# Five layer norms worked in two halves of the tokens

### What does this kernel compute?

```python
def layer_norm_2(x, g, b):
    xf = x.astype(jnp.float32)
    mu = jnp.mean(xf, -1, keepdims=True)
    var = jnp.mean(jnp.square(xf - mu), -1, keepdims=True)
    return ((xf - mu) * lax.rsqrt(var + NORM_EPS) * g + b).astype(x.dtype)

x = layer_norm_2(DEEPNORM_ALPHA * x + m, ln1_g[i], ln1_b[i])
x = layer_norm_2(DEEPNORM_ALPHA * x + conv_ffn(x, ...), ln2_g[i], ln2_b[i])
```

### Which lines change?

The five norms 1 to 5 are computed for tokens 0 to 255 and then for tokens 256 to 511. The last output tiles before a norm (the last one of a feed-forward network, the last two of a mixer's output projection) are multiplied half by half, and the sums and the spreading of the first half stand between the products of the second. `three_with_norm` takes the first half of all eight normed tiles, with the second half's sums and spreading among them, and then the second half. Squares go to two PSUM banks and not to four places in SBUF. The low part of the normed tiles goes from VectorE to GpSimd; the low part of the fourth weight chunk after a norm goes from GpSimd to VectorE, behind the norm. The factor on the residual is applied when the next residual is added. `keep_busy` is gone, and the output leaves in 16 halves of tiles. Some chunks get other slots.

```diff
     def three_with_norm(c, i):
 
         blocks = []
-        for k in range(KD):
-            PE.wait_ge(S.ln_hi, 8 * i + k + 1)
-            for m in range(3):
-                if k == 0:
+        for h in range(2 if i else 1):
+            cols = half(h) if i else slice(0, T)
+            count = halves_before(i) + KD * h if i else 0
+            behind = 1 if i and h == 0 else 0
+            def highs(m, k):
+                if h == 0 and k == 0:
                     blocks.append(chunk(c + m))
+                    if i and i % 2 == 0 and m == 0:
+                        PE.wait_ge(S.six_sum, sixes_before(i) + 2)
                 for part in blocks[m]:
-                    PE.matmul(ps[:, m, :], part[:, k, :], AH[:, k, :], start=(k == 0 and part is blocks[m][0]),
-                              stop=False, skip_group_check=True)
-            PE.wait_ge(S.ln_lo, 8 * i + k + 1)
-            for m in range(3):
-                ins = PE.matmul(ps[:, m, :], blocks[m][0][:, k, :], AL[:, k, :], start=False, stop=(k == KD - 1),
+                    PE.matmul(ps[:, m, cols], part[:, k, :], AH[:, k, cols],
+                              start=(h == 0 and k == 0 and part is blocks[m][0]), stop=False, skip_group_check=True)
+            def lows(m, k):
+                last = k == KD - 1 and (h == 1 or not i)
+                ins = PE.matmul(ps[:, m, cols], blocks[m][0][:, k, :], AL[:, k, cols], start=False, stop=last,
                                 skip_group_check=True)
-                if k == KD - 1:
+                if last:
                     ins.then_inc(S.w_used, 1)
+            for k in range(KD):
+                PE.wait_ge(S.ln_hi, count + k + 1)
+                highs(0, k)
+                highs(1, k)
+                if k >= behind:
+                    highs(2, k - behind)
+                PE.wait_ge(S.ln_lo, count + k + 1)
+                lows(0, k)
+                lows(1, k)
+                if k >= behind:
+                    lows(2, k - behind)
+                if i and h == 0:
+                    if k == SUMS_AFTER:
+                        half_sums(i, 1)
+                    elif k == ROWS_AFTER:
+                        half_rows(i, 1)
+            if behind:
+                highs(2, KD - 1)
+                lows(2, KD - 1)
...
+    def half_columns(slot, data, h, start):
+        for q in range(2 * h, 2 * h + 2):
+            at = 16 * h + 4 * slot + q
+            ins = PE.matmul(ps[:, 7, at:at + 1], data[:, q * P:(q + 1) * P], B.mean_w[:, 0:1],
+                            start=(start and q == 0), stop=False, skip_group_check=True)
+        return ins
+    def half_sums(i, h):
+        PE.wait_ge(S.y_sum, 2 * (i - 1) + h + 1)
+        half_columns(1, B.x_sum, h, h == 0)
+        PE.wait_ge(S.sq_added, adds_before(i) + nth_tile(i, 7, h))
+        half_columns(0, B.sq_sum, h, False).then_inc(S.ln_turned, 1)
+        PE.matmul(ps[:, SHIFT_BANKS[h], half(h)], B.mean_w[:, :], B.x_sum[:, half(h)],
+                  start=True, stop=True).then_inc(S.ln_shift, 1)
+    def half_rows(i, h):
+        PE.wait_ge(S.ln_power, 2 * i + h)
+        for q in range(2 * h, 2 * h + 2):
+            ins = PE.matmul(ps[:, ROW_BANKS[h], q * P:(q + 1) * P], B.stat[:, 1, q:q + 1].broadcast_to([P, P]),
                             B.ident[:, :], start=True, stop=True, skip_group_check=True)
         ins.then_inc(S.ln_rstd, 1)
...
-    def keep_busy(c, n):
-        high, _ = B.weights(c)
-        for _ in range(n):
-            PE.matmul(ps[:, 2, :], high[:, 0:P], high[:, 0:T], start=True, stop=True)
-    def norm(i):
-        follows = AFTER_NORM[i]
-        if follows is not None:
-            c = FIRST_CHUNK[follows]
-            chunk(c)
-            PE.wait_ge(S.x_ready, 8 * i + 3)
-            keep_busy(c, 6)
-        PE.wait_ge(S.y_sum, i)
-        columns(1, B.x_sum, True)
-        PE.wait_ge(S.sq_added, 7 * i + 7)
-        columns(0, B.sq_sum, False).then_inc(S.ln_turned, 1)
-        PE.matmul(ps[:, 6, :], B.mean_w[:, :], B.x_sum[:, :], start=True, stop=True).then_inc(S.ln_shift, 1)
-        if follows is not None:
-            keep_busy(c, 3)
-        inverse_rows_of(i)
-        if follows is not None:
-            keep_busy(c, 8)
...
+        sixth = chunk(base + 6)
+        part(sixth, 6, 0, 0, KD).then_inc(S.half_done, 1)
+        seventh = chunk(base + 7)
+        PE.wait_ge(S.x_ready, tiles_before(i) + 5)
+        part(seventh, 7, 0, 0, KD).then_inc(S.half_done, 1)
+        part(sixth, 6, 1, 0, 5)
+        half_sums(i, 0)
+        part(sixth, 6, 1, 5, KD).then_inc(S.w_used, 1)
+        PE.wait_ge(S.six_sum, sixes_before(i) + 1)
+        part(seventh, 7, 1, 0, 3)
+        half_rows(i, 0)
+        part(seventh, 7, 1, 3, KD).then_inc(S.w_used, 1)
...
+        part(0, 0, 6)
+        PE.wait_ge(S.x_ready, tiles_before(i) + 7)
+        part(1, 0, 6).then_inc(S.w_used, 1)
+        blocks[20] = chunk(base + 20)
+        part(0, 6, 14)
+        blocks[21] = chunk(base + 21)
+        part(0, 14, KF).then_inc(S.half_done, 1)
+        part(1, 6, 11)
+        half_sums(i, 0)
+        part(1, 11, 14).then_inc(S.w_used, 1)
+        part(1, 14, 17)
+        half_rows(i, 0)
+        part(1, 17, KF).then_inc(S.w_used, 1)
...
         eps, to_a, keep = B.norms()[i]
+        follows = AFTER_NORM[i]
+        bias = (keep if to_a is None else to_a)[1]
+        if follows is not None:
+            w_hi(FIRST_CHUNK[follows] + 1)
+        if i % 2 == 0:
+            square(i, 6, 0)
+        square(i, 7, 0)
+        if follows is not None:
+            w_hi(FIRST_CHUNK[follows] + 2)
+        if i % 2 == 0:
+            square(i, 6, 1)
+        for n in range(2 * KD):
+            h, k = divmod(n, KD)
+            SC.wait_ge(S.ln_scaled, halves_before(i) + n + 1)
+            if follows is not None:
+                SC.activation(AH[:, k, half(h)], scaled_place(B, n), ACT.Identity,
+                              bias=bias[:, k:k + 1]).then_inc(S.ln_hi, 1)
+            SC.activation(X[:, k, half(h)], scaled_place(B, n), ACT.Identity,
+                          bias=bias[:, k:k + 1]).then_inc(S.ln_keep, 1)
+            if n == 2:
+                square(i, 7, 1)
+            elif n == 9 and follows is not None:
+                w_hi(FIRST_CHUNK[follows] + 3)
...
-        late = AFTER_NORM[i] is not None
-        if late:
-            own.mark(half_lo(FIRST_CHUNK[AFTER_NORM[i]] + 1, 0))
-        GP.wait_ge(S.ln_stat, i + 1)
-        power(0).then_inc(S.ln_power, 1)
-        if late:
-            half_lo(FIRST_CHUNK[AFTER_NORM[i]] + 1, 1).then_inc(S.w_lo, 1)
-            w_lo(FIRST_CHUNK[AFTER_NORM[i]] + 2)
-            w_lo(FIRST_CHUNK[AFTER_NORM[i]] + 3)
+        follows = AFTER_NORM[i]
+        if follows is not None:
+            w_lo(FIRST_CHUNK[follows] + 1)
+        GP.wait_ge(S.ln_stat, 2 * i)
+        power(0, slice(0, 2)).then_inc(S.ln_power, 1)
+        if follows is None:
+            GP.wait_ge(S.ln_stat, 2 * i + 1)
+            power(0, slice(2, 4)).then_inc(S.ln_power, 1)
+            return
+        w_lo(FIRST_CHUNK[follows] + 2)
+        for n in range(2 * KD):
+            h, k = divmod(n, KD)
+            GP.wait_ge(S.ln_keep, halves_before(i) + n + 1)
+            GP.wait_ge(S.ln_hi, halves_before(i) + n + 1)
+            GP.tensor_tensor(B.AL[:, k, half(h)], B.X[:, k, half(h)], f32(B.AH[:, k, half(h)]),
+                             ALU.subtract).then_inc(S.ln_lo, 1)
+            if n == 4:
+                GP.wait_ge(S.ln_stat, 2 * i + 1)
+                power(0, slice(2, 4)).then_inc(S.ln_power, 1)
+        GP.wait_ge(S.w_lo, FIRST_CHUNK[follows] + 4)
...
+    def norm(i, partial, sixth, seventh):
+        eps, to_a, keep = B.norms()[i]
+        gain = (keep if to_a is None else to_a)[0]
+        marks = {}
+        def statistics(h):
+            cols = slice(2 * h, 2 * h + 2)
+            var, d2 = B.stat[:, 0, cols], B.stat[:, 1, cols]
+            sums = ps[:, 7, 16 * h:16 * h + 8].rearrange("p (a b) -> p a b", a=2)[:, :, cols]
+            VE.wait_ge(S.ln_turned, 2 * i + h)
+            after(own.mark(VE.tensor_copy(B.stat[:, 2:4, cols], sums)))
+            after(own.mark(VE.tensor_tensor(d2, B.stat[:, 3, cols], B.stat[:, 3, cols], ALU.mult)))
+            VE.scalar_tensor_tensor(out=var, in0=B.stat[:, 2, cols], scalar=eps, in1=d2, op0=ALU.add,
+                                    op1=ALU.subtract).then_inc(S.ln_stat, 1)
+        def shifted(n):
+            h, k = divmod(n, KD)
+            marks[n] = own.mark(VE.tensor_tensor(X[:, k, half(h)], X[:, k, half(h)], ps[:, SHIFT_BANKS[h], half(h)],
+                                                 ALU.subtract))
+        def scaled(n):
+            h, k = divmod(n, KD)
+            after(marks[n])
+            if n >= SCALED_PLACES:
+                VE.wait_ge(S.ln_keep, halves_before(i) + n - SCALED_PLACES + 1)
+            VE.scalar_tensor_tensor(out=scaled_place(B, n), in0=X[:, k, half(h)], scalar=gain[:, k:k + 1],
```

(255 more changed lines are left out.)

127 lines of the change are left out of this document (64 added, 63 removed).

### Where does the old version spend its time?

How to read it: one execution, slowest core, us unless ns; L and a number is a source line. 1 busy time by engine, 2 the same in 40 slices (tenths; PEclk the granted TensorE clock), 3 DMA queues, 4 the chain that set the end, 5 groups by cost and what they waited for, 6 DMA issues and landing times.

```text
span 1799.7 us, 19465 instructions
## 1 busy us (share of the span) xinstructions
PE 1751.7 (97%) x7744; PEld 1396.5 (78%) x7744; DVE 943.0 (52%) x1352; ACT 626.0 (35%) x887; POOL 699.7 (39%) x321
## 2 busy tenths in 40 slices
PE   7999999999999999999999999999999999999996
PEld 4546888888877667788888888888888788888885
DVE  7797433321365765654444213688795754444124
ACT  2524222221244664353333213532323533333222
POOL 1112444444443021344444444365543344444442
PEclk9999999999999999999999999999999999999998
DMA  9873433223322020223332232522223233323321
GB/s 356 295 293 115 132 99 101 94 94 98 94 86 67 10 70 26 81 82 94 97 102 94 94 96 92 187 94 94 82 94 117 71 96 103 95 94 94 104 94 71
DMA packets 54538, 195.76 MB, mean 109 GB/s; under 512 B 6188, under 2 KB 7406, under 8 KB 52590
## 3 DMA queue, kind: packets, MB, share of 16 engines
q1 hardware_dynamic: 52781, 188.37, 31.2%
q10 hardware_dynamic: 1666, 6.14, 1.0%
HBM read 181.90 MB, written 12.58 MB: 108 GB/s over the span
## 4 chain that ended last, share of the span: by engine, by line
PE 84%; DVE 8%; DMA 2%; POOL 2%; issue 1%; ACT 1%; SPq 0%; DVEq 0%; ACTq 0%; POOLq 0%
PE ps L520 25%; PE ps L522 25%; PE ps L521 25%; PE ps L547 2%; DMA mod_ring<-in_mod_t 1%; PE ps L576 1%; PE ps L551 1%; POOL w_lo L1622 1%; DVE mod_ring L1793 1%; PE ps L679 1%; DVE probs_t_lo L2218 1%; DVE softmax_stats L2162 1%; DMA n_values<-in_hy_fw_out 1%; PE ps L686 1%; PE ps L592 0%
## 5 line engine op out<-in xcount | busy, mean ns | idle before, releaser
L1622 POOL TENSOR_TENSOR w_lo<-w_raw,w_hi 128x1024 fp32r<-128x1024 f32 (+1 forms) x234 | 569.1, 2433 | 816.1 <-ACT w_hi L1124 722.1
L1124 ACT ACTIVATE w_hi<-w_raw 128x1024 fp32r<-128x1024 f32 (+1 forms) x238 | 251.4, 1057 | 792.9 <-PE ps L522 760.5
L520 PE MATMUL ps<-act_hi,w_hi 128*128 128x512 f32 x1240 | 485.5, 392 | 5.6 <-DVE x_residual L1879 2.9
L522 PE MATMUL ps<-act_hi,w_lo 128*128 128x512 f32 x1240 | 482.7, 389 | 0.0
L521 PE MATMUL ps<-act_lo,w_hi 128*128 128x512 f32 x1240 | 482.6, 389 | 0.0
L520 PEld LDWEIGHTS ps<-act_hi,w_hi 128*128 128x128 f32 x1240 | 232.9, 188 | 55.5 <-DVE x_residual L1879 3.8
L521 PEld LDWEIGHTS ps<-act_lo,w_hi 128*128 128x128 f32 x1240 | 232.9, 188 | 48.6 <-issue 0.7
L522 PEld LDWEIGHTS ps<-act_hi,w_lo 128*128 128x128 f32 x1240 | 232.8, 188 | 48.5
L520 PE MATMUL ps<-f_hidden_hi,w_hi 128*128 128x512 f32 x528 | 208.2, 394 | 0.0
L522 PE MATMUL ps<-f_hidden_hi,w_lo 128*128 128x512 f32 x528 | 207.4, 393 | 0.0
L521 PE MATMUL ps<-f_hidden_lo,w_hi 128*128 128x512 f32 x528 | 205.6, 389 | 0.0
(11 more groups left out here) (309 smaller groups left out, 2459.0 us busy)
## 6 DMA issues: line engine op xcount, KB each, us to landing
w_raw<-in_w_stream SPq DMA_DIRECT2D x250, 512.0 KB, 3.5
mod_ring<-in_mod_t SPq DMA_DIRECT2D x18, 512.0 KB, 11.1
x_tokens<-in_mod_t SPq DMA_DIRECT2D x18, 512.0 KB, 9.7
spectra<-filter_spectra SPq DMA_DIRECT2D x16, 512.0 KB, 8.5
hy_filter<-spectra SPq DMA_DIRECT2D x8, 1024.0 KB, 4.8
mod_ring_more<-in_mod_t SPq DMA_DIRECT2D x12, 512.0 KB, 11.1
x_residual<-in_xT ACTq DMA_DIRECT2D x8, 256.0 KB, 12.1
x_tokens<-in_x_tokens SPq DMA_DIRECT2D x1, 2048.0 KB, 13.1
```

Of the source, the lines that this page charges most:

```text
L520: PE.matmul(o, lh, rh, start=start, stop=False, **kw)
L522: return PE.matmul(o, ll, rh, start=False, stop=stop, **kw)
L1124: SC.activation(B.weights(c)[0][:, 0:n], B.WR[:, c % 2, 0:n], ACT.Copy).then_inc(S.w_hi, 1)
L1622: GP.tensor_tensor(low[:, 0:n], B.WR[:, c % 2, 0:n], f32(high[:, 0:n]), ALU.subtract).then_inc(S.w_lo, 1)
```

### How fast was the old version?

| what | value |
|---|---|
| time, median of 3 | 1803.09 us (1801.82 to 1807.96) |
| profiled execution: its time, its span | 1801.05 us, 1799.7 us |
| TensorE busy | 1751.7 us, 97% of the span |
| VectorE, ScalarE, GpSimd busy | 52%, 35%, 39% |
| chain that ended last | TensorE 84%, VectorE 8%, DMA 2%, GpSimd 2% |
| granted TensorE clock, whole span | 0.991 |
| norm 1: start of the last product before, of the first product after | 511.02, 519.50 us |
| norm 2 | 749.41, 757.82 us |
| norm 3 | 1119.28, 1128.98 us |
| norm 4 | 1409.21, 1419.42 us |
| norm 5: start of the last product before, end of the span | 1780.81, 1799.7 us |

### Faster or slower?

New time over old: 0.9892, so faster.

The changed kernel takes 1782.93 us (median of 4 runs, 1781.82 to 1784.62) against 1802.6 us before: ratio 0.9892, 95% interval 0.988 to 0.9903. The profiled execution spans 1780.5 us against 1799.7 us.

What follows compares the result with a forecast made beforehand. TensorE was taken as the bound, idle only at norms. Each inner norm: 9.2 us gained, 4.7 paid, 1 to 3 of waits; four give about 8 us, the tail about 2: 1794 us, range 1783 to 1804.

Steps and rivals of the forecast that it cites:

- The estimate of 6 us for a half's chain: Inner norms: a half's chain takes 6 us against 5.8 us of covering half products, leaving a few tenths exposed per half.
- 1 to 3 us of new waits: Each inner norm: new waits cost 1 to 3 us, subtracted from the gain along with the extra work.
- 9.2 us gained: Each inner norm: 9.2 us gained by running one half's chain while TensorE multiplies the other half.
- 4.7 us paid for extra work on TensorE: Each inner norm: 3.2 us of sums, shift and spreading in the stream, plus 1.5 us for split products.
- about 8: Four inner norms together: 1.5 to 3.5 us gained in each, taken as about 8 us.
- The small products: Each norm: sixteen sum products (about 2 us), the shift and the spreading, together 3.2 us in TensorE's stream.
- The split: Each norm: two half products take 0.24 us against 0.23 for a full one; some 130 split ones add 1.5 us.
- The tail: Last norm to the span's end: about 2 us gained; one half's chain and eight tiles still follow the last product.
- TensorE stops only at the norms: Whole kernel: products follow every 0.23 us, stopping only where a norm must finish; inner gaps total 36.8 us.
- The way to the slower side: Norms: both halves wait, the clock falls without dummy products, 3.3 us of waits a half, 1812 us; slower had chance 0.14.
- what lets VectorE keep ahead: Normed half tiles: with low parts on GpSimd, VectorE needs about 0.8 us each, ahead of TensorE's nine products (1.08 us).

### Why was the prediction wrong in its size?

Main cause of the gain: each norm is a chain through all engines (column sums, statistics, inverse root, spreading, scaling), and before the change TensorE waited it out, 8.4 to 10.2 us in each of four norms. Now the chain of one half of the tokens runs while TensorE multiplies the other half, and the gap is 0.12 us in all four. With nothing undone but the place of the first half's sums and spreading, behind all products instead of between them, the kernel took 1801.63 us against 1782.93: 18.7 of the 19.7 us were lost, 7.4 of them by a lower clock behind the reopened gaps.

- The direction and the mechanism, a chain hidden beside the other half's products: held. The estimate of 6 us for a half's chain against 5.8 us of covering products was tight; in norm 1 TensorE had from 505.22 to 512.73 us, 7.5 us with the small products (column sums, shift and spreading) among it, and the chain was ready 0.56 us early.
- What was wrong is one term of the sum: "1 to 3 us of new waits" in each inner norm, beside 9.2 us gained and 4.7 us paid for extra work on TensorE. One wait arose, for the first low part behind GpSimd's low part of the third chunk, and it cost 0.4 to 0.7 us a norm (steps of 0.82, 0.52, 0.83 and 0.59 us, less a pitch of 0.12). The places of the sums and the spreading in TensorE's order left it no other wait in the inner norms. With 0.6 us for the waits the same sum gives 3.9 us a norm; measured were 3.35, 3.57, 4.50 and 4.10, which is 15.5 us in all.
- The sum was also rounded down: 1.5 to 3.5 us a norm make 6 to 14 us for four, 10 in the middle, and "about 8" was carried on.
- The extra work of TensorE had been put at 4.7 us a norm; in norm 1 it was 4.1. The small products take 3.0 us there, as forecast to a few tenths, and the products right behind them come 0.5 us late in all. The split was over-sized at 1.5 us. The three-chunk stretch has 144 half products of 0.119 us mean pitch, without the waits and the odd steps beside small products, against 72 of 0.232 before, and the last output tile 132 of 0.116 against 66 of 0.229; that is 0.4 and 0.2 us more. Norm 1 then adds up: its gap of 8.48 us, less one product's pitch of 0.23, less 4.1 of extra work, less 0.8 for the wait and the step behind it, leaves 3.4 us, and 3.35 were measured.
- The tail was forecast at 2 us and gave 3.2: the last product starts 12.9 us before the end and not 18.9, and 2.8 of these 6.0 us are lost ahead of it. No run undid this part alone.
- That TensorE stops only at the norms was a wrong reading, without effect on the sum: in the kernel before it also waits, among others, 4.9 us for a filter's spectrum on ScalarE and 3.6 us for the attention's probabilities, and in the changed kernel 5.2 and 3.6 us.
- The way to the slower side was a chain that stays bare and a clock that falls without dummy products. It did not come about: no gap is left, and the changed kernel's granted clock over the stretch from 160 to 1770 us is 1.00. But its danger is real. With the first half's chain bare, the clock fell at each gap and the kernel lost 18.7 us; with ten dummy products in each of those gaps it took 1794.24 us. So 7.4 us were the clock there, and most of the other 11.3 the chain; some 1.5 of these are a lower clock in the Hyena mixer, of open cause.
- The dummy products of the kernel before cost nothing on balance: without them it took 1809.2 us and not 1802.7. So their absence is not where the gain comes from.
- GpSimd's low parts were taken as what lets VectorE keep ahead. With the low parts back on VectorE the kernel took 1790.98 us, but only some 3 us of that loss lay in the norms. Of the 5.2 us lost in the Hyena mixer, 2.2 came from a weight chunk issued late behind the slower norm and 3.0 from two stretches at the lower clock.
- What the lighter work adds is not shown by itself. With the first half's chain bare and the clock kept up the kernel is still 7.5 us faster than before (1794.24 against 1801.73): 3.2 us are the tail, and the rest holds the second half's chain, which stays hidden in that run, and the lighter work together.

Two half products need two loads of weights where a full one needs one, and yet the pitch halves. Both traces show it: a load takes 0.19 us, and the half products follow one another every 0.12 us. The Trainium skill, page "TensorE: Matmul & The Clock Gate", section "Step-by-step: what each phase is for", says that the next tile's weights load while the present product runs; the trace agrees.

### What carries over to other kernels?

Where a reduction over all features stands between two projections, cut the tokens, not the features: the last products of one half cover the chain of the other, if the small products are put into the stream about where their inputs come ready (in norm 1 the spreading waited 1.1 us for its place, and nothing was lost by it). Price a hidden chain by the one input that comes last at the first use, not by a flat allowance for waits. A gap on TensorE was paid twice here, once as a wait (2.4 to 3.0 us a norm) and once as a slower clock (1.0 to 2.4), so an experiment that opens a gap should also be run with the gap filled.

### What was not expected of the hardware?

The clock fell although TensorE was not idle for long at a time. In the kernel with the first half's chain bare, the gap of norm 1 held 14 small products, and its two idle times were 0.89 and 1.12 us; the granted clock was still 0.50, the lower level, from 515.7 to 522.5 us, 0.72 on the mean from 511.8 to 524, and the half products stood 0.21 us apart. With ten products of 512 columns added to each gap it was granted 1.00. The Trainium skill, page "TensorE: Matmul & The Clock Gate", section "What's actually happening", says that the lower clock is the default and that activity releases it; these two runs agree with it.
